# Three of four token tiles projected ahead of stick-breaking attention, the fourth among the first attention steps

## What was changed

`front_part` plans only the projections of tiles 0 to 2, in 13 steps in place of 24. The four of tile 3 stay in the queue, behind the first four tasks of pair 1, with the load of pair 2's weights after them. The norm of tile 2 was one run of eight multiplies on VectorE ahead of the front steps; it becomes a task of four parts with two multiplies each. The norm of tile 3 starts in the last front step and does its multiplies in attention steps -5 and -4. The folds of pair 1 take steps 2 to 9, and the `sum` tasks begin one step later. Waits that counted projections by `4 * jh + ...` now take the ordinal at which the plan puts them, since the order is no longer by pairs.

```diff
@@ Plan.__init__
         self.queue_pair(1, -100)
+        self.queue[0:9] = self.queue[5:9] + self.queue[0:5]
@@ Plan.front_part
-        tasks = [t for _, t in self.queue if t.kind in "kqvz"]
+        tasks = [t for _, t in self.queue if t.kind in "kqvz" and t.tt < 3]
         self.queue = [e for e in self.queue if e[1] not in tasks]
         sums = [Task("sum", 0, 3, jo, nsteps=4, bank=False) for jo in range(8)]
-        norm = Task("norm", 0, 3, nsteps=3, bank=False)
-        freed = {}
-        begin = {i: [t] for i, t in enumerate(tasks[:12])}
-        begin.update({14 + i: [t] for i, t in enumerate(tasks[12:])})
+        norms = {tt: Task("norm", 0, tt, nsteps=nsteps, bank=False) for tt, nsteps in ((2, 4), (3, 3))}
+        begin = {i: [t] for i, t in enumerate(tasks)}
         for i in range(8):
-            begin[i].append(sums[i])
-        begin[11].append(norm)
-        for i in range(24):
+            begin[i + 1].append(sums[i])
+        begin[0].append(norms[2])
+        begin[12] = [norms[3]]
+        for i in range(13):
             self.advance(self.front)
-            for t in begin.get(i, ()):
+            for t in begin[i]:
...
-            if 4 <= i < 20 and i % 2 == 0:
-                self.step(after, i // 2, self.front)
-        assert not self.inflight and after.done
+            if 2 <= i < 10:
+                self.step(after, i, self.front)
+        assert after.done and all(not t.bank or i > t.free_at for t, i in self.inflight)
@@ build_nc; the same form for qev, vev, zb and zg, in the loads and in prep
+        at = lambda kind, jh, tt, name: plan.task[(kind, jh, tt)].at[name]
...
-                    w.wait_ge(s_kev, 4 * jh + b // 2 + 1)
-                    w.wait_ge(s_qev, 4 * jh + qt + 1)
+                    w.wait_ge(s_kev, at("k", jh, b // 2, "kev"))
+                    w.wait_ge(s_qev, at("q", jh, qt, "qev"))
@@ tensor, ahead of the attention steps
-            w.wait_ge(s_kev, 4)
-            w.wait_ge(s_qev, 4)
-            w.wait_ge(s_vev, 4)
-            w.wait_ge(s_zb, 4)
+            w.wait_ge(s_kev, 3)
+            w.wait_ge(s_qev, 3)
+            w.wait_ge(s_vev, 3)
+            w.wait_ge(s_zb, 3)
@@ vector, part
+                    elif t.kind == "norm" and t.tt == 2:
+                        normalize_b(6, range(2 * i, 2 * i + 2))
@@ vector, ahead of the front steps
             part(plan.front_after[1:])
-            normalize_b(6, range(8))
             part(plan.front)
```

More of the change, by code:

```diff
@@ L487, in part @@
                         buf = t.jh % 2
-                        w.wait_ge(s_pj, 16 * (t.jh - 1))
+                        w.wait_ge(s_pj, max(at(kind, t.jh - 2, 3, "pj") for kind in "kqvz"))
                         load(wB_d, t.jh, wch[:, buf], s_w[buf])
@@ L697, in tensor @@
                     w.wait_ge(s_A, u + 1)
-                    w.wait_ge(s_vev, 4 * jh + b // 2 + 1)
+                    w.wait_ge(s_vev, at("v", jh, b // 2, "vev"))
                     for par in range(2):
@@ L848, in part @@
                         squares(7, [t.jo], sq)
-                    elif t.kind == "norm" and i == 0:
+                    elif t.kind == "norm" and t.tt == 3 and i == 0:
                         rsqrt(7, rstd[:, 1, :])
@@ L950, in part @@
                         if t.jh >= 2:
[L952 to L955, removed]
+                            w.wait_ge(s_kev, at("k", t.jh - 2, 3, "kev"))
+                            w.wait_ge(s_qev, at("q", t.jh - 2, 3, "qev"))
+                            w.wait_ge(s_zb, at("z", t.jh - 2, 3, "zb"))
+                            w.wait_ge(s_vev, at("v", t.jh - 2, 3, "vev"))
                         e.tensor_copy(out=bias3[:, buf, :], in_=bank(t)[:, 0:4]).then_inc(s_b3, 1)
@@ L1122, in vector @@
                     w.wait_ge(s_av, u + 1)
-                    w.wait_ge(s_zg, 4 * jh + qt + 1)
+                    w.wait_ge(s_zg, at("z", jh, qt, "zg"))
                     e.tensor_tensor(out=gate(jh, qt), in0=ps[:, 6, :], in1=gate(jh, qt), op=ALU.mult).then_inc(s_oz, 1)
```

## What the kernel has to compute

```python
D_MODEL, BATCH, SEQ, CONV_K, N_HEADS, HEAD_DIM = 1024, 8, 2048, 3, 16, 64

def short_conv_layer(x, c, mod_w, mod_b, norm_g, w_in, conv_w, w_out):
    shift, scale, gate = modulation(c, mod_w, mod_b, 3)
    h = modulated_norm(x, norm_g, shift, scale)
    b_gate, c_gate, u, z = jnp.split(h @ w_in, 4, axis=-1)
    y = b_gate * causal_dwconv(c_gate * u, conv_w)
    y = y * jax.nn.silu(z)
    return x + gate[:, None, :] * (y @ w_out)

def stick_breaking_attention(q, k, v):      # per block of 128 queries, keys up to its end
        z = jnp.einsum('bhqd,bhkd->bhqk', qb, kb) * inv_sqrt_d
        mask = kpos < qpos
        log_beta = jax.nn.log_sigmoid(z)
        log_1m_beta = jnp.where(mask, log_beta - z, 0.0)
        suffix = lax.cumsum(log_1m_beta, axis=3, reverse=True) - log_1m_beta
        a = jnp.where(mask, jnp.exp(log_beta + suffix), 0.0)
        outs.append(jnp.einsum('bhqk,bhkd->bhqd', a.astype(vb.dtype), vb))

def stick_breaking_layer(x, c, k, v, ...):  # k, v = hkv @ w_kv, hkv another modulated norm of x
    h = modulated_norm(x, norm_g, shift, scale)
    q, z = jnp.split(h @ w_qz, 2, axis=-1)
    o = stick_breaking_attention(split_heads(q), k, v)
    o = o * jax.nn.silu(z)
    return x + gate[:, None, :] * (o @ w_out)
# the output is rmsnorm(x, final_norm_g)
```

## Baseline

| | |
|---|---|
| time, median of 3 runs | 1117.87 us (1115.78 to 1227.69) |
| the profiled execution, its slowest core's span | 1115.09 us, 1113.6 us |
| spans of the eight cores | 1109.8 to 1113.6 us |
| busy, TensorE (PE) / VectorE (DVE) / ScalarE (ACT) / GpSimd (POOL) | 85% / 82% / 70% / 9% |
| first score matmul (L729) begins | 418.05 us |
| PE, DVE, ACT busy in tenths, slices 13 to 18 of 40 (27.8 us each) | PE 9 8 7 8 8 7; DVE 8 4 5 7 9 9; ACT 5 2 3 7 9 9 |

### Its profile

The page is one execution under the profiler, slowest core; times in us unless marked ns, Lnnn a source line. Parts: engine busy times, 40 slices in busy tenths (PEclk is TensorE's granted clock), DMA queues, the critical chain, the costliest instruction groups (busy, mean ns, idle before and its releaser), DMA issues.

```text
span 1113.6 us, 19177 instructions; the slowest of 8 cores (1109.8 to 1113.6 us)
## 1 busy us (share of the span) xinstructions
PE 948.4 (85%) x6012; PEld 408.9 (37%) x6112; DVE 910.3 (82%) x1532; ACT 779.1 (70%) x935; POOL 99.5 (9%) x111
## 2 busy tenths in 40 slices
PE   0379999999998978878989989889989999888886
PEld 0035444444444434323433434334334344332222
DVE  0563778989848457999999999999999999978886
ACT  0225435336455237999999999999999999976793
POOL 0022311211345010000000000000000000000000
PEclk9989999999999989989999999999999999999998
DMA  8989883772340012020011020020020020102104
GB/s 208 221 192 168 176 262 100 211 199 83 96 77 1 1 20 39 1 39 1 2 15 24 2 39 2 1 39 1 2 39 2 1 39 1 20 1 77 53 25 151
DMA packets 26978, 73.13 MB, mean 66 GB/s; under 512 B 2176, under 2 KB 2176, under 8 KB 26880
## 3 DMA queue, kind: packets, MB, share of 16 engines
q1 hardware_dynamic: 19392, 48.83, 14.3%
q0 software_dynamic: 7488, 23.07, 12.4%
HBM read 84.47 MB, written 8.39 MB: 83 GB/s over the span
## 4 chain that ended last, share of the span: by engine, by line
PE 54%; ACT 14%; issue 12%; DVE 12%; DMA 5%; SPq 1%; DVEq 0%; ACTq 0%
PE ps L661 14%; PE ps L623 9%; PE ps L568 5%; PE ps L702 4%; PE ps L711 4%; ACT scratch_sb L883 4%; PE ps L574 4%; DMA xT_sb<-modT 4%; ACT scratch_sb L868 4%; PE ps L729 4%; PE ps L690 3%; PE ps L632 3%; PE ps L735 2%; ACT scratch_sb L873 2%; DVE wch_sb L962 1%
## 5 line engine op out<-in xcount | busy, mean ns | idle before, releaser
L883 ACT ACTIVATE scratch_sb<-ps 128x2048 bf16<-128x2048 f32 (+1 forms) x160 | 275.0, 1719 | 37.6 <-PE ps L735 19.5
L623 PE MATMUL ps<-xn_sb,wch_sb 128*128 128x512 bf16 x753 | 180.6, 381 | 25.4 <-DVE scratch_sb L986 9.6
L1112 DVE TENSOR_TENSOR scratch_sb<-scratch_sb 128x2048 bf16<-128x2048 bf16 (+1 forms) x160 | 177.5, 1110 | 4.0 <-ACT scratch_sb L868 3.7
L661 PE MATMUL ps<-xn_sb,scratch_sb 128*128 128x512 bf16 x746 | 171.9, 379 | 1.2
L868 ACT ACTIVATE scratch_sb<-ps 128x1024 bf16<-128x1024 f32 (+1 forms) x160 | 152.1, 950 | 17.7 <-PE ps L711 16.9
L873 ACT ACTIVATE scratch_sb<-scratch_sb 128x1024 bf16<-128x1024 bf16 (+1 forms) x160 | 158.2, 989 | 0.0
L1096 DVE TENSOR_SCALAR scratch_sb<-scratch_sb 128x2048 bf16<-128x2048 bf16 (+1 forms) x160 | 101.3, 633 | 29.2 <-ACT scratch_sb L883 28.5
L623 PEld LDWEIGHTS ps<-xn_sb,wch_sb 128*128 128x128 bf16 x768 | 73.1, 98 | 118.1 <-issue 38.6
L729 PE MATMUL ps<-scratch_sb 64*128 64x512 bf16 (+1 forms) x640 | 91.4, 363 | 20.7 <-ACT scratch_sb L883 20.7
L661 PEld LDWEIGHTS ps<-xn_sb,scratch_sb 128*128 128x128 bf16 x768 | 74.5, 98 | 88.4 <-issue 0.2
L1118 DVE TENSOR_TENSOR scratch_sb<-scratch_sb 128x1024 bf16<-128x1024 bf16 (+1 forms) x160 | 100.5, 628 | 0.3
(11 more groups left out here) (92 smaller groups left out, 1162.6 us busy)
## 6 DMA issues: line engine op xcount, KB each, us to landing
xn_sb<-modT SPq DMA_DIRECT2D x44, 512.0 KB, 5.3
xT_sb<-modT SPq DMA_DIRECT2D x20, 512.0 KB, 14.1
wch_sb<-wB POOLq DMA_DIRECT2D x16, 512.0 KB, 7.8
xT_sb<-xT SPq DMA_DIRECT2D x3, 2048.0 KB, 18.9
scratch_sb<-wA POOLq DMA_DIRECT2D x12, 512.0 KB, 13.8
outT<-xT_sb SPq DMA_DIRECT2D x3, 2048.0 KB, 7.2
wch_sb<-wA POOLq DMA_DIRECT2D x4, 512.0 KB, 12.4
xT_sb<-xT POOLq DMA_DIRECT2D x4, 512.0 KB, 6.2
```

Of the source, the lines that this page charges most:

```text
L623: m = e.matmul(bank(t), lhsT=wch[:, buf, kc, g * 128:(g + 1) * 128], rhs=xn[:, t.tt, kc, :], start=(kc == 0), stop=(kc == 7))
L661: i = e.matmul(ps[:, (4 * k + gi) % 6, :], lhsT=WCH(j)[:, kc, g * 128:(g + 1) * 128], rhs=xn[:, tt, kc, :], start=(kc == 0), stop=(kc == 7))
L883: e.activation(out=Xb[:, u % NX, :, :, c0:TT].rearrange("p a b c -> p (a b) c"), in_=ps[:, 0:4, c0:TT], func=AF.Exp, scale=0.125).then_inc ...
L1112: e.tensor_tensor(out=Xs, in0=Xs, in1=Pb[:, s % 2, None, :, c0s:TT].to_broadcast([128, 2, 2, TT - c0s]), op=ALU.mult).then_inc(s_A, 1)
```

## Forecast, written ahead of the run

No single busy engine bounds the stretch ahead of attention: TensorE waits in turn for VectorE. Removing 18.9 us, less 3 for a new wait and 2.9 for moved tasks, gains 13 us: 1105 us, range 1098 to 1115.

## On the chip

The edit saved 1.5% of the run time.

The changed kernel takes 1099.51 us (median of 4 runs, 1098.25 to 1101.39) against 1117.03 us before: a ratio of 0.9848, with a 95% interval of 0.9826 to 0.9870, or 17.0 us at the ratio. The forecast was 1105 us in a range of 1098 to 1115. One of the four runs before, 1227.69 us, was a slow one and stands outside the ratio. The spans of the eight cores went from 1109.8 to 1113.6 us to 1089.7 to 1097.6 us.

A forecast was written before the change was run, and what follows sets the result against it.

The forecast's parts named there:

- What is removed: Between convolution and first score matmul: three TensorE waits and tile 3's four projections leave the path, 18.9 us.
- waits of 6.3, 2.5 and 1.5 us: Ahead of attention, TensorE waits for tile 3's norm, additions behind tile 2's norm, and pair 1's last fold; all removed.
- 8.6 us of projections: Ahead of attention: tile 3's four projections, at granted clock 0.80, leave the path, about 8.6 us.
- What is given back for the norm: First two attention steps: tile 3's norm on VectorE delays the eviction freeing the shared bank, a new 3 us wait.
- What the moved tasks cost: Late in pair 0: VectorE is full, so evictions and the gate's last product lengthen the path by about 2.9 us.
- What was forecast to cost nothing: Pair 2's weights load later but still four steps ahead of use; no effect expected.
- The rival: In attention: four moved tasks cost about 4.1 us each, norm wait returns; loss some 4 us, 1122 us; no separate chance.

The follow-up runs named there:

- the kernel without the stall: Changed kernel with tile 3's norm in four parts of two multiplies instead of two of four: ratio to before 0.9817, median 1098.06 us.

## Afterwards

### Why the prediction was right, and which of its terms were off

The forecast was a gain of 13 us (1105 us), the measurement 17.0 us (1099.5 us), inside the range. The direction, the place and the main mechanism held: ahead of attention TensorE waited in turn for VectorE, and the changed kernel starts attention before it deals with tile 3. Two terms of the sum were off by 2 us each, and there the account behind the number did not hold.

**The main cause.** The first score matmul begins 20.7 us sooner after the end of the convolution (62.98 us of stretch became 42.33, median of the cores), and the first pair of heads gives 5.0 us of it back. Of the 20.7 us, 5.8 come from the spreading of tile 2's norm and the folds (with that part alone the stretch took 57.15 us and the kernel 0.9945 of its time before). The other 14.8 are the part that brings attention forward: 5.9 us of waiting for tile 3's norm, 7.6 us for four projections that no longer stand ahead of it, and 1.3 us by difference. The last fits the clock behind the wait: with the spreading alone the first two projections after it took 4.91 to 5.50 us, where two at full clock take 3.7. Hiding the wait alone would not have done: with twenty projections ahead of attention, ordered so that the norm was hidden, the kernel took 0.9891 of its time before, the changed one 0.9848.

**What is removed: 18.9 us forecast, 20.7 measured.** The sum counted waits of 6.3, 2.5 and 1.5 us and 8.6 us of projections. Two of the waits did not go whole. Of the 2.5 us, 1.3 are left. Of the 1.5 us for the last fold, 1.3 are left too, as a wait for the eviction of the last front projection, which had ended only 0.4 us before that fold. Against these 2.6 us stand two things that the sum left out: a fourth wait, of 1.4 us, for VectorE behind the convolution's last tile, and 1.8 us of TensorE's time elsewhere in the stretch, by the low clock (mean granted clock 0.92 before, 1.00 after). On core 2 that makes 19.5 us, and its stretch is 19.6 shorter. So the term came near in part by misses that cancel.

**What is given back for the norm: 3 us forecast; 1.7 on three cores and 3.2 to 3.4 on five.** So much further apart are the first two score exponentials than before (3.7 us; after 5.4 to 5.5 and 6.9 to 7.1). The mechanism was the one named: the eviction that frees the one bank stands behind the multiplies on VectorE, and TensorE waited 2.5 us for it. But all eight multiplies stand in the first attention step, not in the first two, and the forecast did not think of the clock: on the five cores the eight matmuls behind the wait took 3.36 to 3.54 us in place of 1.89. That 3 us came so near is partly luck, since half of it on these cores is the clock. With two of the eight multiplies moved behind that eviction the wait was 1.3 us, the projection ran at full clock on all cores, and the first pair took 1.2 us less on a core without the fall and 3.9 less in the median.

**What the clock took late in the first pair: nothing forecast, 1.1 us on the same five cores.** The exponentials of units 22 and 23 came 3.7 us apart there and 2.6 on the others, with a granted clock of 0.58 on core 4. Why it falls on these cores is open; one core had it in the kernel without the stall too.

**What the moved tasks cost: 2.9 us forecast, 0.7 measured.** Four more tasks in attention, with six multiplies ahead of the eviction, lengthened the first pair from 95.62 us (front spread alone) to 96.36. The step that failed is that VectorE was taken as full, by one stretch of 10 us in which it was busy for 9.79, so that its 2.9 us would lengthen the path by as much. The rows below are from the exponential of unit 8 to that of unit 16, and from there to that of unit 23; the time of the stretch comes first, then the busy time of PE, PEld, DVE, ACT and POOL. Core 2, before:

```profile
450.21:483.19 32.98, 29.25 (x205) 12.38 (x206) 31.06 (x63) 30.31 (x31) 0.00 (x0) 1.00 0.01 1
483.19:509.09 25.90, 19.34 (x103) 5.04 (x102) 24.16 (x41) 25.10 (x24) 1.05 (x2) 0.87 0.24 41
```

and after:

```profile
429.75:461.30 31.55, 28.77 (x235) 12.75 (x238) 30.38 (x61) 30.08 (x31) 0.00 (x0) 1.00 0.08 13
461.30:489.00 27.70, 23.71 (x157) 8.90 (x158) 27.14 (x47) 27.36 (x28) 1.05 (x2) 1.00 0.22 39
```

Late in the pair, where the four tasks land, VectorE has 3.0 us more work, as forecast, and the stretch is 1.8 us longer; over all cores it was 25.3 to 26.0 us before, so it is 1.7 to 2.4 longer. The stretch before it is 1.4 us shorter: the shift of all tasks by four steps took 0.7 us of VectorE's work out of it and 0.7 us of its idle time. Over both, VectorE worked 2.3 us more and idled for 1.7 us in place of 3.7, and that is where most of the cost went. Why the shifted order leaves fewer gaps is not shown.

The clock has a smaller part. Before, it fell once late in the pair on every core:

```profile
488.00:492.00 4.00, 2.33 (x8) 0.30 (x6) 3.97 (x8) 4.00 (x5) 0.00 (x0) 0.50 0.95 172
```

Four cores took 25.3 to 25.4 us for the late stretch and four 25.9 to 26.0, with most of the difference in one unit, which took 3.6 to 3.7 us or 4.3 to 4.4. The forecast's own row for this place had a granted clock of 0.66, and it was not priced. With the four tasks there the granted clock stayed at 1.00 on cores 0 to 2. What the fall cost in all is not shown; in the earlier stretch the clock was 1.00 in both kernels.

The Trainium skill, "TensorE: Matmul & The Clock Gate", section "What's actually happening", says that the gate gives either half or all of the pulses, 1.2 or 2.4 GHz, by how busy TensorE has lately been. The trace agrees on the two levels: the row above stands at 0.50, which is 1.2 GHz, and the rows at 1.00 are 2.4 GHz. How busy TensorE is in a row of 4 us does not tell them apart here: it was busy for 2.33 us at 0.50, and in the changed kernel for 2.51 us at 1.00:

```profile
480.00:484.00 4.00, 2.51 (x16) 0.69 (x12) 3.69 (x7) 4.00 (x4) 0.00 (x0) 1.00 0.99 186
```

**What was forecast to cost nothing.** The load of the third pair's weights comes later, and the second pair took 78.64 us in both kernels.

**The other side.** The rival, by which every moved task costs a whole attention step of 4.1 us and the norm's wait comes back whole, failed in both halves: 0.7 us for the four tasks together, and 2.5 us in place of 6.3.

### What to carry to other kernels

When a pipelined phase waits for the last part of its input, look whether its first steps need that part at all; start on what is ready and let the rest come as tasks, at some 0.6 to 0.7 us each here instead of 1.83 us ahead of the phase. Cut what runs on the engine that also evicts the shared bank into pieces, and look in the timeline how many of them really come ahead of the eviction: two multiplies of eight moved behind it saved 1.2 us of waiting. Price a wait of TensorE with what the granted clock does behind it: here that was worth as much as some of the waits. And before an engine is taken as full, add up its idle time over the whole stretch in which the work will land, not over the fullest 10 us of it.

### What the runs showed of the hardware

- The same program with the same wait of 2.5 us let the clock fall on five cores and not on three; behind it eight matmuls of 128x512 took 3.36 to 3.54 us or 1.89 us. After a wait of 5.89 us they took 3.25 to 3.57 us on all eight cores, and after one of 1.3 us 1.89 us on all eight.
- Late in the first pair the same program on the same work fell to a granted clock of 0.58 on one core and stayed at 1.00 on another (units 22 to 23 in 3.73 and 2.59 us). The median of the eight cores shows neither value of such a pair of groups; the cores must be read one by one.
- The end of the convolution, which no kernel here changes, lay between 350.7 and 358.0 us from core to core and trace to trace, which is 7.3 us against a gain of 17.0; only differences from that point on could be read to a tenth of a microsecond.
